# A decoder layer on 8 cores: VectorE's division of an attention unit moved from inside the next unit's score chain to ahead of it

### What is the reference?

```python
def _sink_attend(q, k, v, dist, valid, sinks):
    s = jnp.einsum('...qhgd,...khd->...hgqk', q, k).astype(jnp.float32) * (HEAD_DIM ** -0.5)
    s = s - _alibi_slopes()[:, :, None, None] * dist[..., None, None, :, :]
    s = jnp.where(valid[..., None, None, :, :], s, NEG_INF)
    sink = sinks.astype(jnp.float32)[:, :, None, None]
    m = jnp.maximum(jnp.max(s, axis=-1, keepdims=True), sink)
    p = jnp.exp(s - m)
    p = p / (jnp.sum(p, axis=-1, keepdims=True) + jnp.exp(sink - m))
    return jnp.einsum('...hgqk,...khd->...qhgd', p.astype(v.dtype), v)
```

### Which lines change?

The division of the old unit, its wait for the reciprocal included, is issued directly behind the reciprocal and so ahead of the new unit's bias add. Before, it was issued between the new unit's bias add and its max reduction, except for the last three units of each chunk, where no new unit's chain was left to weave it into: those stay where they were. All instructions and their operands are the same.

```diff
@@ -1332,7 +1332,7 @@
-            def softmax(ci, qb, hk, divide):
+            def softmax(ci, qb, hk):
                 kbs = kblocks(ci, qb)
                 sl = hk % 2
@@ -1347,8 +1347,6 @@
                 biased = nlog[sl][:, :].rearrange("p (a b k) -> p b a k", b=2, k=256)[:, :, :, off:256]
                 e.tensor_tensor(out=biased, in0=scored, in1=base[:, off:256].unsqueeze(1).unsqueeze(1).to_broadcast([128, 2, 2, nk]),
                                 op=ALU.add).then_inc(S["dve_S"], tick("dve_S", ci, qb, hk))
-                if divide:
-                    divided(ci, *divide)
                 e.wait_ge(S["dve_S"], at("dve_S", ci, qb, hk))
                 e.tensor_reduce(out=mx4[sl][:], in_=nlog[sl][:, :].rearrange("p (h k) -> p h k", k=256)[:, :, off:256], op=ALU.max,
                                 axis=AX.X).then_inc(S["dve_mx4"], tick("dve_mx4", ci, qb, hk))
@@ -1367,10 +1365,6 @@
                 e.tensor_tensor(out=rc[sl][:], in0=po[:, :, 64], in1=es[hk][:], op=ALU.add).then_inc(S["dve_den"], tick("dve_den", ci, qb, hk))
                 e.wait_ge(S["dve_den"], at("dve_den", ci, qb, hk))
                 e.reciprocal(out=rc[sl][:], in_=rc[sl][:]).then_inc(S["dve_rc"], tick("dve_rc", ci, qb, hk))
-
-            def divided(ci, qb, hk):
-                sl = hk % 2
-                po = ps[:, 5, 0:260].rearrange("p (h d) -> p h d", d=65)
                 e.wait_ge(S["dve_rc"], at("dve_rc", ci, qb, hk))
                 if hk == 0 and qb >= 2:
                     e.wait_ge(S["pe_oT"], at("pe_oT", ci, qb - 2))
@@ -1381,17 +1375,11 @@
-                divide = None
                 for item in order_conv(ci):
                     if item[0] == "S":
-                        softmax(ci, *item[1:], divide)
-                        divide = None
+                        softmax(ci, *item[1:])
                     elif item[0] == "D":
                         attended(ci, *item[1:])
-                        if item[1:] in attention_units(ci)[-3:]:
-                            divided(ci, *item[1:])
-                        else:
-                            divide = item[1:]
```

### What does the profiler show before the change?

The page is one execution under the profiler, slowest core; times in us unless marked ns, Lnnn a source line. Parts: engine busy times, 40 slices in busy tenths (PEclk is TensorE's granted clock), DMA queues, the critical chain, the costliest instruction groups (busy, mean ns, idle before and its releaser), DMA issues.

```text
span 1415.5 us, 28213 instructions; the slowest of 8 cores (1400.7 to 1415.5 us)
## 1 busy us (share of the span) xinstructions
PE 1248.0 (88%) x8860; PEld 720.0 (51%) x8997; DVE 756.7 (53%) x1594; ACT 653.6 (46%) x1489; POOL 115.4 (8%) x297
## 2 busy tenths in 40 slices
PE   1687889898999999888999899999879989979996
PEld 1354555554555545555556465544555555435442
DVE  1355773226566445788422666644548832646644
ACT  3434663116545544576411754452436732455522
POOL 1010110000000000011000010000101100101000
PEclk9998999999999999999999999999979999989999
DMA  9757466864798568531375455455994247557563
GB/s 178 147 115 125 75 106 118 134 112 77 120 149 150 110 130 177 151 71 34 81 139 97 90 92 100 79 118 100 182 212 69 53 81 136 90 111 118 97 115 106
DMA packets 38464, 160.86 MB, mean 114 GB/s; under 512 B 8048, under 2 KB 11120, under 8 KB 30192
## 3 DMA queue, kind: packets, MB, share of 16 engines
q0 software_dynamic: 29648, 127.97, 53.8%
q1 hardware_dynamic: 8672, 31.07, 7.2%
HBM read 277.03 MB, written 13.89 MB: 206 GB/s over the span
## 4 chain that ended last, share of the span: by engine, by line
PE 50%; DVE 16%; issue 13%; ACT 10%; DMA 9%; DVEq 1%; ACTq 0%; POOL 0%; POOLq 0%; SPq 0%
PE ps L452 34%; PE ps L813 9%; DVE B_sb L1508 5%; DVE C_sb L1503 5%; ACT ge L1081 4%; DMA arena<-ckT 2%; PE ps L642 2%; DMA ring<-wadaT_t 2%; DMA ring<-wq_t 1%; DMA ring<-wmg_t 1%; ACT sg L974 1%; ACT hT L879 1%; DVE mx L1353 1%; PE ps L721 1%; PE ps L630 1%
## 5 line engine op out<-in xcount | busy, mean ns | idle before, releaser
L452 PE MATMUL ps<-hT,ring 128*128 128x512 bf16 (+2 forms) x4456 | 744.5, 323 | 56.9 <-DVE arena L1515 12.4
L452 PEld LDWEIGHTS ps<-hT,ring 128*128 128x128 bf16 x4544 | 412.9, 99 | 368.0 <-issue 110.3
L813 PE MATMUL ps<-ring,arena 128*128 128x512 bf16 x729 | 164.6, 382 | 5.0 <-DMA ring<-wdn_t 2.9
L1081 ACT ACTIVATE ge<-B_sb 128x512 bf16<-128x512 bf16 (+2 forms) x132 | 66.7, 505 | 169.0 <-DVE B_sb L1508 169.0
L1460 DVE TENSOR_TENSOR C_sb<-ps,sg 128x512 bf16<-128x512 f32 (+2 forms) x96 | 51.5, 536 | 169.0 <-PE ps L452 167.3
L1046 ACT ACTIVATE sg<-ps 128x512 bf16<-128x512 f32 (+2 forms) x96 | 45.1, 473 | 193.0 <-PE ps L452 143.3
L452 PE MATMUL ps<-arena,ring 128*128 128x512 bf16 (+2 forms) x766 | 125.7, 317 | 0.1
L1515 DVE TENSOR_TENSOR arena<-ps,ge 128x512 bf16<-128x512 f32 (+2 forms) x132 | 70.8, 536 | 100.7 <-ACT ge L1081 97.4
L813 PEld LDWEIGHTS ps<-ring,arena 128*128 128x128 bf16 x748 | 72.8, 98 | 91.2 <-issue 8.1
L974 ACT ACTIVATE sg<-xl,mneg 128x256 bf16<-128x256 f32 (+1 forms) x256 | 106.7, 490 | 3.2 <-POOL mneg L1643 3.2
L452 PEld LDWEIGHTS ps<-arena,ring 128*128 128x128 bf16 x768 | 70.1, 98 | 48.2
(11 more groups left out here) (141 smaller groups left out, 1099.6 us busy)
## 6 DMA issues: line engine op xcount, KB each, us to landing
ring<-wup_t POOLq DMA_DIRECT2D x66, 512.0 KB, 7.2
ring<-wmg_t POOLq DMA_DIRECT2D x24, 1024.0 KB, 10.3
ring<-wcv_t POOLq DMA_DIRECT2D x24, 768.0 KB, 9.1
ring<-wdn_t POOLq DMA_DIRECT2D x12, 1024.0 KB, 8.5
x<-xin SPq DMA_DIRECT2D x17, 512.0 KB, 13.5
y<-x SPq DMA_DIRECT2D x17, 512.0 KB, 6.7
ring<-wadaT_t POOLq DMA_DIRECT2D x8, 1024.0 KB, 16.4
ring<-wq_t POOLq DMA_DIRECT2D x6, 1024.0 KB, 10.9
```

Of the source, the lines that this page charges most:

```text
L452: ins = e.matmul(ps[:, b, 0:n], lhsT=lhs(kc), rhs=rhs(kc), start=(kc == 0), stop=(kc == 7))
L813: ins = e.matmul(ps[:, tt, 0:512], lhsT=AR[:, jf, tt * 128:(tt + 1) * 128], rhs=wv[:, jf - a, :], start=(jf == 0), stop=(jf == NJF - 1))
L1081: e.activation(out=ge[buf][:, 0:n], in_=B_sb[buf][:, 0:n], func=AF.Gelu).then_inc(S["act_ge"], tick("act_ge", ci, jf, gi))
```

### How fast was the old version?

| | before |
|---|---|
| time, median of 3 runs | 1415.01 us (1414.66 to 1415.75) |
| the profiled execution's own time | 1416.99 us |
| its span, slowest core (0) | 1415.5 us |
| spans of the 8 cores | 1400.7 to 1415.5 us |
| TensorE (PE) busy | 1248.0 us, 88% |
| VectorE (DVE) busy | 756.7 us, 53% |
| ScalarE (ACT) busy | 653.6 us, 46% |
| GpSimd (POOL) busy | 115.4 us, 8% |
| mean granted TensorE clock, core 0 | 0.971 |

### What was predicted before the run?

TensorE, busy 88% of the span, ends the chain, so VectorE's order counts only where TensorE waits. Gain 8.4 us less a 3 us price, net about 5.5 us off 1415.0: 1409.5 us, range 1404 to 1418.

### Faster or slower?

The kernel now needs 0.53% less time.

| | before | after |
|---|---|---|
| time, median | 1415.12 us (1414.66 to 1415.75, 4 runs) | 1407.57 us (1405.83 to 1409.52, 4 runs) |
| ratio after to before | | 0.9947, 95% interval 0.9929 to 0.9964 |
| span of the profiled execution, slowest core | 1415.5 us (core 0) | 1408.0 us (core 1) |
| mean span of the 8 cores in it | 1409.7 us | 1400.9 us |
| mean granted TensorE clock, mean of the 8 cores | 0.973 | 0.976 |

What follows compares the result with a forecast made beforehand.

Steps and rivals of the forecast that it cites:

- The start times of the step: VectorE's order in the shown convolution and attention step: division 1.04 us earlier, reduction and score chain 0.29 us later.
- The gain at the values product: TensorE's 12 waits for the values bank: 1.04 us each, 12.5 us; 0.7 us each, 8.4 us, after stops at exponentials.
- The price of the later score chain: Some 15 short steps, where transposes closely follow the exponentials, lose about 0.2 us each, 3 us.
- The strongest case against the change: All 55 units with moved divisions pay 0.29 us, 16 us; some 8 us return: about 1423 us; chance of slower 0.14.
- The evacuation's wait: TensorE's wait on the output's evacuation stays as it is, 15.1 us.

### Why was the prediction right, and what it left out?

The change moved VectorE's division of an old attention unit from behind the new unit's bias add to ahead of it. The forecast was 1409.5 us (1404 to 1418), 5.5 us less; measured were 1407.57 us against 1415.12 us, 7.5 us less, a ratio of 0.9947 (0.9929 to 0.9964). The mechanism was right. The size came out near by luck: three terms of the sum were off and nearly cancel, and a whole term, the clock, was missing.

**The main cause.** The product of probabilities and values has one PSUM bank, and TensorE may not write it again before VectorE's division has read it. The division now starts 0.28 us behind the reciprocal instead of 1.31 us, so the bank is free a microsecond sooner, and TensorE's wait for it fell from 17.3 to 8.6 us, the mean of eight cores. Two kernels show that it is this release. With VectorE's order as changed but TensorE held until the new unit's bias add was done as well, the gain was gone: ratio 1.0029 (1.0003 to 1.0055). With only the 13 divisions moved that TensorE had been seen waiting for, it was all there: 0.9937 (0.9915 to 0.9959), while moving the 42 others alone gave 1.0005 (0.9990 to 1.0019). That the bank has to change hands whole is also what the Trainium skill says, "PSUM — Partial Sum Buffer", section "PSUM bank collisions raise a hardware error": two engines must not be in one bank of the same partitions at the same time, whichever columns they use. No run here let them collide.

**The start times of the step.** Foretold: division 1.04 us earlier, the new unit's max reduction 0.29 us later. Measured against the reciprocal: 1.03 us earlier and 0.30 us later. Both came from gaps between start times in the trace before the change: bias add to reduction in a step without a division (1.33 us), and denominator to reciprocal, a dependent pair like reciprocal to division. The denominator of the step, whose reciprocal starts at 582.93:

```profile
582.67 0.15 DVE L1367 TENSOR_TENSOR rc<-ps,es 128x4 f32<-128x4 f32 x1
```

**The gain at the values product.** Foretold: 12 waits shorter by 1.04 us each, 12.5 us, of which 8.4 us (0.7 us each) are left when some of the following transposes then wait for their exponentials. Measured: the waits for the division are 8.7 us shorter, and the earlier arrival at the exponentials costs 1.3 us of that (next paragraph), so 7.4 us are left. The full 12.5 us could not come, for four of the 12 waits were shorter than 1.04 us (0.94, 0.62, 0.94 and 0.66 us).

**The price of the later score chain.** Foretold: some 15 steps losing 0.2 us each, 3 us. This term was too large. With only the 42 divisions moved that nobody waited for, the wait for the exponentials grew by 0.5 us, in two steps by 0.24 us each, all of TensorE's waits for division, evacuation and exponentials together by 1.1 us, and the time did not move clear of noise. After the whole change the wait for the exponentials grew by 1.8 us. The same two steps account for 0.5 us of it. The other 1.3 us stand where TensorE arrives sooner at transposes whose exponentials come when they come; with the 13 divisions alone this is all there is, and the wait grew by 2.3 us, to 5.6 us. That part is gain handed back and no price of the 0.3 us. The strongest case against the change was that every unit pays 0.29 us, 1423 us in all. It is refuted: 42 of the 55 such delays together cost at most 0.19% by their interval.

**The evacuation's wait.** The prediction had it stay as it was, 15.1 us: TensorE's wait for ScalarE to copy the transposed output out of PSUM (L1011). It rose to 16.2 us. Timeline of the kernel after, core 1, near the second chunk's end:

```profile
674.61 0.61 PE L664 MATMUL ps<-ident_b,o_sb 128*128 128x128 bf16 x8
675.81 0.40 PE L655 MATMUL ps<-vsb,xn 128*128 128x65 bf16 x8 [0.60 <-DVE o_sb L1371]
676.21 1.01 ACT L1011 ACTIVATE arena<-ps 128x1024 bf16<-128x1024 bf16 x1
677.47 0.75 PE L642 MATMUL ps<-ident_b,sg 128*128 128x128 bf16 x8 [1.26 <-ACT arena L1011]
```

and of the kernel before, core 0:

```profile
678.71 0.61 PE L664 MATMUL ps<-ident_b,o_sb 128*128 128x128 bf16 x8
680.31 1.01 ACT L1011 ACTIVATE arena<-ps 128x1024 bf16<-128x1024 bf16 x1
680.76 0.40 PE L655 MATMUL ps<-vsb,xn 128*128 128x65 bf16 x8 [1.45 <-DVE o_sb L1377]
681.57 1.01 PE L642 MATMUL ps<-ident_b,sg 128*128 128x128 bf16 x8 [0.41 <-ACT arena L1011]
```

Where the values product stands between the output's transposes (L664) and the next unit's transposes (L642), the latter wait for ScalarE to copy the former out, and the copy does not start sooner: 1.60 us behind the start of the output's transposes both times. The two waits were 1.45 and 0.41 us and are 0.60 and 1.26 us: the sum is 1.86 us both times. A shorter wait in front of a fixed one gains nothing. The wait for the convolution's weights in the first chunk also rose, from 8.2 to 9.5 us as the mean of the cores. Whether the change did this is not shown: single cores lie between 7.0 and 9.6 us before and between 7.5 and 11.7 us after.

**What was missing.** Counted in waits at the values product, the exponentials and the evacuation, TensorE gained 5.8 us (8.7 less 1.8 and 1.1). That this is close to the 5.5 us forecast is luck: the gain was 1.0 us smaller than its term, the evacuation took 1.1 us that was not counted, and the price was 2.5 us smaller. The measured 7.5 us holds a second term that the prediction did not have: the clock. Behind waits of 2.33, 2.12 and 1.45 us in the second chunk the granted clock fell to 0.50, and 15 matmuls of 128x512 behind the first of these waits took 4.74 us. With eleven of the old kernel's waits for the values bank filled by matmuls whose result nobody reads, TensorE was busy, but of the values products behind the three falls two came no earlier and the first by 0.14 us. There the same 15 took 3.40 us, the falls between 140 and 220 and between 560 and 720 us were gone and the kernel was 3.7 us faster, ratio 0.9974 (0.9960 to 0.9988). The change shortened those waits to 1.16, 0.96 and 0.60 us and removed most of the falls with them. The Trainium skill, "TensorE: Matmul & The Clock Gate", section "What's actually happening", names the same two levels, 1.2 and 2.4 GHz, and says that the lower one is the default and that activity releases it. The kernel with the filled waits agrees.

The terms do not add up exactly: 5.8 and 3.7 make 9.5 us, or 8.2 us if the 1.3 us at the weights belong to the change. The median moved by 7.5 us (5.1 to 10.0 by the interval), the mean span of the cores by 8.8 us. How the gain divides between waits and clock is therefore known only roughly: the 3.7 us alone have an interval of 1.7 to 5.7 us, and whether the two terms are independent was not tested.

### What carries over to other kernels?

Between two orders of the same instructions on an engine that is off the critical path, ask which result frees something that the bottleneck is seen waiting for, and put that first: here 13 of 55 placements carried everything and the rest were indifferent. Count the gain only up to the next wait that does not move, such as an evacuation whose start is fixed. And look at the granted clock behind each wait of the matmul engine: a wait can cost its own length and then slow the work behind it.

### What did the runs show of the hardware that had not been expected?

A fall of the granted clock did not need a long stop. Waits of 1.45 to 2.33 us, each among short matmuls, were followed by a stretch at 0.50, and behind the longest it cost 1.34 us on 15 matmuls of 128x512. Nor does the length of the wait decide alone: before the change, two other waits for the same bank (1.80 and 1.68 us on core 0, ending at 212.29 and 600.67 us) brought no fall on any core, while the one of 1.45 us, with another of 0.41 us close behind it, brought one on six of the eight. After the change one fall was left on three of the eight cores in the second chunk, behind two waits close together, 0.60 and 1.26 us, while the same two waits brought none on the other five. So with the same program in the same execution the clock falls on some cores and not on others.
